# A shift applied as a bias after the projections, four rope tiles inside attention, and a PSUM copy on VectorE

### Which function is being tuned?

```python
shift1, scale1, gate1, shift2, scale2, gate2 = split(silu(c) @ mod_w + mod_b, 6)
h = rmsnorm(x, g_pre_mix) * (1.0 + scale1) + shift1
q, k, v, lx, lg = split(h @ w_in)                     # 512, 128, 128, 512, 512 columns
attn = latent_attention(rope_2d(q), rope_2d(k), v, k_ctx, v_ctx, sink)
#      prompts: context_attention(q, k, v, sink)
xc = centred_conv(lx, conv_w, conv_b)                 # 4 taps
lru = (scan_forward(xc) + scan_backward(xc)) * gelu(lg)   # gates r, i from xc
x = x + gate1 * rmsnorm(concat([attn, lru]) @ w_out, g_post_mix)
h2 = rmsnorm(x, g_pre_mlp) * (1.0 + scale2) + shift2
x = x + gate2 * rmsnorm(square(relu(h2 @ w_up)) @ w_down, g_post_mlp)
# outputs: x, k, v, last scan states
```

### What was edited?

- `hT` gets the scale only. The shift is multiplied by the projection weights on its own: `SHB` holds the shift as bf16 plus its rounding rest, 64 columns each, and one product with w_lx, w_lg, w_kv and w_q gives a bias. For lx and lg it is a column (`BIAS`), added in ScalarE's read of PSUM; for k, v and q it is a row (`ROWB`) that one more matmul with `ONES` adds to each tile.
- mod_w is loaded in the order 2, 3, w_lx, 0, 1, and its first piece no longer waits for the second half of x. The rope tables are loaded after w_lx.
- Rope tiles 6 to 9 move from ahead of attention to its steps 0, 2, 4 and 7. PSUM banks ahead of attention go round in 6, not 8.
- The steps of the LRU and of the mod_w pieces in attention are placed anew, and so are their loads.
- VectorE, not ScalarE, copies the transposed mix out of PSUM.

```diff
-MOD_BUF = [0, 1, 2, 3, 4, 5, 6, 7, 5, 6, 7, 5]
+MOD_BUF = [4, 8, 0, 1, 5, 4, 7, 6, 5, 6, 7, 5]
+ROPE = [(0, 0), (1, 0)] + [(th, jj) for th in range(2) for jj in range(1, 5)]
+RP_AT = {0: 6, 2: 7, 4: 8, 7: 9}
+RP_DVE = {t + 1: j for t, j in RP_AT.items()}
-NORM_AT = {LAST[m // 2] + 7 + 4 * (m % 2): m for m in range(16)}
+NORM_AT = {LAST[m // 2] + 6 + 4 * (m % 2): m for m in range(16)}
-MIXC_AT = {LAST[i] + 14: i for i in range(8)}
+MIXC_AT = {LAST[i] + 13: i for i in range(8)}
-LRU_AT = {"lx0": -24, "lx1": -22, "edges": -20, "conv0": -19, "tap0": -17, "tap1": -15, "tap2": -13, "xcb": -12,
-          "gate0": 0, "gate1": 2, "a0": 4, "a1": 5, "gate2": 5, "a2": 6, "gate3": 7, "sqrt": 9, "ux": 10, "u": 12, "scan0": 14, "scan1": 16, "sum": 17}
+BASE = {1: 6, 2: 32, 3: 46}
+LRU_AT = {'lx0': -23, 'lx1': -23, 'edges': -23, 'conv0': -22, 'tap0': -15, 'tap1': -13, 'tap2': -11, 'xcb': -22, 'gate0': 2, 'gate1': 2, 'a0': 3, 'a1': 6, 'gate2': 3, 'a2': 4, 'gate3': 6, 'sqrt': 9, 'ux': 10, 'u': 11, 'scan0': 16, 'scan1': 17, 'sum': 9}
-        STEPS[20 * (_c - 1) + 4 + _off].append((_what, _c))
+        STEPS[BASE[_c] + _off].append((_what, _c))
-MOD_AT = {2: 4, 4: 5, 20: 6, 26: 7, 34: 8, 40: 9, 48: 10, 54: 11}
+MOD_AT = {5: 4, 12: 5, 15: 6, 23: 7, 41: 8, 43: 9, 53: 10, 66: 11}
-BANK = {use: k % 8 for k, use in enumerate(PRE)}
+BANK = {use: (k + 2) % 6 for k, use in enumerate(PRE)}
...
+        def pe_bias_cols(pe, wt, b, col):
+            for m in range(4):
+                for k in range(8):
+                    ins = pe.matmul(bank(b)[:, col + 2 * m:col + 2 * m + 2], lhsT=wt[:, k, m * 128:(m + 1) * 128], rhs=SHB[:, k, 63:65], start=k == 0, stop=k == 7)
+            ins.then_inc(b_mm, 1)
+        def pe_bias_row(pe, wt, b, n):
+            for k in range(8):
+                ins = pe.matmul(bank(b)[:, 0:n], lhsT=SHB[:, k, :], rhs=wt[:, k, 0:n], start=k == 0, stop=k == 7)
+            ins.then_inc(b_mm, 1)
         def pe_rp(pe, j):
...
+            for k in range(8):
+                pe.matmul(out, lhsT=wt[:, k, col:col + 128], rhs=hT[:, k, th * 512:(th + 1) * 512], start=k == 0, stop=False)
+            pe.wait_ge(bias_ok, 2 if jj == 0 else 3)
+            pe.matmul(out, lhsT=ROWB[:, row:row + 128], rhs=ONES, start=False, stop=True).then_inc(rp_mm, 1)
...
-            for n in range(4):
+            for n in (2, 3):
                 pe_gemc(pe, n)
             for q in range(7, 16):
                 pe_xT(pe, q)
...
+            for n in (0, 1):
+                pe_gemc(pe, n)
+            pe.wait_ge(sh_ok, 3)
+            pe_bias_cols(pe, wlx, 7, 16)
             pe.wait_ge(d_wkv, 16)
-            pe.wait_ge(d_wq, 16)
-            for j in range(5):
+            pe_bias_row(pe, wkv, 6, 256)
+            pe.wait_ge(ones_ok, 1)
+            for j in range(2):
                 pe_rp(pe, j)
...
-            act.activation(out=LXB[c % 2][:, 2 * th:2 * th + 2, 2:258], in_=bank(BANK[("lx", 2 * c + th)]).rearrange("p (s n) -> p s n", s=2), func=AF.Copy).then_inc(lx_cp, 1)
+            act.activation(out=LXB[c % 2][:, 2 * th:2 * th + 2, 2:258], in_=bank(BANK[("lx", 2 * c + th)]).rearrange("p (s n) -> p s n", s=2), func=AF.Identity, bias=BIAS[:, c:c + 1]).then_inc(lx_cp, 1)
...
-            act.wait_ge(modc_ok, 3)
+            act.wait_ge(modc_ok, 2)
-                act.activation(out=hT[:, k, g * 512:(g + 1) * 512], in_=bank(q % 7), func=AF.Identity, scale=modc[:, 8 + k:9 + k], bias=modc[:, k:k + 1]).then_inc(a_hTa, 1)
+                act.activation(out=hT[:, k, g * 512:(g + 1) * 512], in_=bank(q % 7), func=AF.Copy, scale=modc[:, 8 + k:9 + k]).then_inc(a_hTa, 1)
...
-                if t in MIXC_AT:
-                    act.wait_ge(gemv_ok, 1)
-                    act_mixc(act, MIXC_AT[t])
...
+        def dve_mixc(dve, i):
+            dve.wait_ge(mixt_ok, i + 1)
+            dve.wait_ge(gemv_ok, 2)
+            dve.tensor_copy(out=mixT[:, 0:4, i * 128:(i + 1) * 128], in_=bank(4).bitcast(BF16)[:, 0:512].rearrange("p (c n) -> p c n", c=4)).then_inc(mixc_ok, 1)
...
-            pool.wait_ge(d_xa[1], 16)
-            for n in range(4):
-                pool_modw(pool, n)
+            pool.wait_ge(d_xa[0], 16)
+            pool_modw(pool, 2)
+            pool_modw(pool, 3)
             pool.dma_start(out=wlx.rearrange("p k n -> p (k n)"), in_=wlx_d).then_inc(d_wlx, 16)
+            pool_modw(pool, 0)
+            pool_modw(pool, 1)
```

More of the change, by code:

```diff
@@ L33 @@
 NVEC2 = 136
-MOD_BUF = [0, 1, 2, 3, 4, 5, 6, 7, 5, 6, 7, 5]
-MODW_USE = [1, 1, 1, 1, 1, 1, 1, 1, 2, 2, 2, 3]
+MOD_BUF = [4, 8, 0, 1, 5, 4, 7, 6, 5, 6, 7, 5]
+MODW_USE = [1, 1, 1, 1, 1, 2, 1, 1, 2, 2, 2, 3]
+ROPE = [(0, 0), (1, 0)] + [(th, jj) for th in range(2) for jj in range(1, 5)]
+ROPE_BUF = [0, 1, 2, 0, 1, 2, 3, 2, 3, 2]
+RP_AT = {0: 6, 2: 7, 4: 8, 7: 9}
+RP_DVE = {t + 1: j for t, j in RP_AT.items()}
+NORM_OFF = 6
+MIXT_OFF = 13
+MIXC_OFF = 13
 MB_IDX = {4: 0, 5: 1, 10: 2, 11: 3}
@@ L57 @@
 PV_AT = {LAST[m // 2] + 2 + 4 * (m % 2) + c: (m, c) for m in range(16) for c in range(4)}
-NORM_AT = {LAST[m // 2] + 7 + 4 * (m % 2): m for m in range(16)}
-MIXT_AT = {LAST[i] + 13: i for i in range(8)}
-MIXC_AT = {LAST[i] + 14: i for i in range(8)}
-NSTEP = NU + 15
-LRU_AT = {"lx0": -24, "lx1": -22, "edges": -20, "conv0": -19, "tap0": -17, "tap1": -15, "tap2": -13, "xcb": -12,
-          "gate0": 0, "gate1": 2, "a0": 4, "a1": 5, "gate2": 5, "a2": 6, "gate3": 7, "sqrt": 9, "ux": 10, "u": 12, "scan0": 14, "scan1": 16, "sum": 17}
+NORM_AT = {LAST[m // 2] + NORM_OFF + 4 * (m % 2): m for m in range(16)}
+MIXT_AT = {LAST[i] + MIXT_OFF: i for i in range(8)}
+MIXC_AT = {LAST[i] + MIXC_OFF: i for i in range(8)}
+NSTEP = NU + MIXC_OFF + 1
+BASE = {1: 6, 2: 32, 3: 46}
+LRU_AT = {'lx0': -23, 'lx1': -23, 'edges': -23, 'conv0': -22, 'tap0': -15, 'tap1': -13, 'tap2': -11, 'xcb': -22, 'gate0': 2, 'gate1': 2, 'a0': 3, 'a1': 6, 'gate2': 3, 'a2': 4, 'gate3': 6, 'sqrt': 9, 'ux': 10, 'u': 11, 'scan0': 16, 'scan1': 17, 'sum': 9}
 STEPS = [[] for _ in range(NSTEP)]
@@ L68 @@
     for _c in range(1 if _off >= 0 else 2, 4):
-        STEPS[20 * (_c - 1) + 4 + _off].append((_what, _c))
-MOD_AT = {2: 4, 4: 5, 20: 6, 26: 7, 34: 8, 40: 9, 48: 10, 54: 11}
[L73 to L77, removed]
+        STEPS[BASE[_c] + _off].append((_what, _c))
+MOD_AT = {5: 4, 12: 5, 15: 6, 23: 7, 41: 8, 43: 9, 53: 10, 66: 11}
+MOD_DVE = {t + 1: n for t, n in MOD_AT.items()}
+PRE = [("lx", n) for n in range(4)] + [("rp", j) for j in range(2)] + [("kv", t) for t in range(8)] + [("gate", n) for n in range(8)] + [("rp", j) for j in range(2, 6)] + [("lg", m) for m in range(8)]
 GEN = []
@@ L85 @@
             GEN.append(("lx", 2 * _c + int(_what[2])))
+    if _t in RP_AT:
+        GEN.append(("rp", RP_AT[_t]))
     if _t in MOD_AT:
@@ L89 @@
 S_BANK = [0, 1, 2, 5]
-BANK = {use: k % 8 for k, use in enumerate(PRE)}
+BANK = {use: (k + 2) % 6 for k, use in enumerate(PRE)}
 BANK.update({use: 6 + k % 2 for k, use in enumerate(GEN)})
-BEFORE = {b: a for a, b in zip(PRE, PRE[8:])}
+BEFORE = {b: a for a, b in zip(PRE, PRE[6:])}
 BEFORE.update({b: a for a, b in zip(GEN, GEN[2:])})
@@ L162, in build @@
         modc2 = sb("modc2", [128, 24], F32)
+        BIAS = sb("bias", [128, 8], F32)
         MBR0 = sb("MBR", [128, 512], F32)
@@ L203, in build @@
         KVS = [carve(XB, 48320 + 1024 * t, 1024, F32) for t in range(8)]
-        RPC = [carve(XB, 56512 + 4096 * i, 2048, F32) for i in range(2)] + [carve(XA, 28672, 2048, F32)]
-        RPS = [carve(XB, 58560 + 4096 * i, 2048, F32) for i in range(2)] + [carve(XA, 30720, 2048, F32)]
+        RPC = [carve(XB, 56512 + 4096 * i, 2048, F32) for i in range(2)] + [carve(XA, 28672, 2048, F32), RD[:, 6, :].bitcast(F32)]
+        RPS = [carve(XB, 58560 + 4096 * i, 2048, F32) for i in range(2)] + [carve(XA, 30720, 2048, F32), RD[:, 7, :].bitcast(F32)]
         PT = [carve(XB, 56512 + 1024 * i, 1024, BF16) for i in range(8)] + [carve(XA, 59904 + 1024 * i, 1024, BF16) for i in range(2)]
@@ L212, in build @@
         STG23 = STG[:, 2:4, :].bitcast(BF16).rearrange("p a n -> p (a n)")
-        MODW = [carve(XB, i * 8192, 8192, BF16) for i in range(4)] + [RDH[0], A32, A48, carve(XB, 48320, 8192, BF16)]
+        MODW = [carve(XB, i * 8192, 8192, BF16) for i in range(4)] + [RDH[0], A32, A48, carve(XB, 48320, 8192, BF16), RDH[1]]
+        ROWB = carve(XA, 58368, 1536, BF16)
+        ONES = carve(XA, 61952, 1024, BF16)
+        SHB = HB[:, 1, :].rearrange("p (k n) -> p k n", k=8)
         hT = RC
@@ L241, in build @@
         d_nst = sem("d_nst")
+        sh_ok, b_mm, bias_ok, ones_ok = (sem(n) for n in ("sh_ok", "b_mm", "bias_ok", "ones_ok"))
         silu_ok, silub_ok, gemc_ok, modc_ok, gemv_ok, modadd, mod_ok = (sem(n) for n in ("silu_ok", "silub_ok", "gemc_ok", "modc_ok", "gemv_ok", "modadd", "mod_ok"))
@@ L352, in pe_S @@
                 pe.wait_ge(p_ok, k - 2)
+            if k == 38:
+                pe.wait_ge(rp_out, 10)
             m, col, slot, ctx = UNITS[k]
@@ L439, in tensor_program @@
                 pe_gates(pe, 0, r)
```

(81 more changed lines are left out.)

77 lines of the change are left out of this document (36 added, 41 removed).

### What does the profiler show before the change?

How to read it: one execution, slowest core, us unless ns; L and a number is a source line. 1 busy time by engine, 2 the same in 40 slices (tenths; PEclk the granted TensorE clock), 3 DMA queues, 4 the chain that set the end, 5 groups by cost and what they waited for, 6 DMA issues and landing times.

```text
span 493.5 us, 6799 instructions; the slowest of 8 cores (488.7 to 493.5 us)
## 1 busy us (share of the span) xinstructions
PE 397.8 (81%) x2315; PEld 197.2 (40%) x2315; DVE 219.3 (44%) x304; ACT 214.1 (43%) x404; POOL 80.5 (16%) x76
## 2 busy tenths in 40 slices
PE   0231599988657587686988999999998999999995
PEld 0221547333224243343453644444443444444442
DVE  0320429997865863833877533334442101222222
ACT  4720323865877969743875433333331110011111
POOL 0240017795405121040001001010000000000000
PEclk9975599999859658659999999999999999999999
DMA  7999999800699995432999900999902022222121
GB/s 183 315 154 171 163 194 170 182 1 2 102 167 178 239 198 101 86 59 48 298 198 220 184 21 0 157 161 166 195 6 85 1 85 86 86 86 83 47 84 43
DMA packets 14097, 61.76 MB, mean 125 GB/s; under 512 B 2384, under 2 KB 4976, under 8 KB 9456
## 3 DMA queue, kind: packets, MB, share of 16 engines
q0 software_dynamic: 5728, 35.88, 44.0%
q1 hardware_dynamic: 8336, 25.45, 15.8%
HBM read 87.75 MB, written 9.45 MB: 197 GB/s over the span
## 4 chain that ended last, share of the span: by engine, by line
PE 67%; DMA 10%; ACT 9%; issue 6%; DVE 4%; POOL 3%; SPq 0%; ACTq 0%; DVEq 0%; POOLq 0%
PE ps L531 22%; PE ps L516 22%; DMA XB<-mod_w_p 6%; PE ps L319 6%; DMA RF<-x_p 3%; PE ps L394 3%; PE ps L357 2%; PE ps L363 1%; PE ps L377 1%; PE ps L435 1%; ACT RF L542 1%; PE ps L275 1%; ACT XB L569 1%; PE ps L314 1%; PE ps L347 1%
## 5 line engine op out<-in xcount | busy, mean ns | idle before, releaser
L531 PE MATMUL ps<-XB,XA 128*128 128x512 bf16 x512 | 110.7, 379 | 1.9 <-DVE XA L908 1.9
L531 PEld LDWEIGHTS ps<-XB,XA 128*128 128x128 bf16 x512 | 50.0, 98 | 62.5 <-issue 2.4
L908 DVE TENSOR_TENSOR XA<-STG 128x512 bf16<-128x512 f32 x64 | 44.2, 692 | 64.5 <-ACT STG L691 64.5
L691 ACT ACTIVATE STG<-ps 128x512 f32<-128x512 f32 x64 | 38.1, 598 | 69.5 <-PE ps L516 68.7
L516 PE MATMUL ps<-RC,RD 128*128 128x512 bf16 x256 | 55.6, 379 | 0.0
L319 PE MATMUL ps<-RC,XA 128*128 128x512 bf16 x208 | 46.1, 379 | 4.7 <-ACT XB L643 1.8
L918 DVE SCALAR_TENSOR_TENSOR STG<-ps,stat,RF 128x1024 f32<-128x1024 f32 x7 | 9.0, 1284 | 83.5 <-ACT stat L715 83.5
L711 ACT ACTIVATE STG<-ps 128x1024 bf16<-128x1024 f32 x7 | 7.2, 1025 | 87.9 <-PE ps L531 87.9
L357 PE MATMUL ps<-XA,XB 64*128 64x512 bf16 x76 | 19.3, 502 | 24.1 <-ACT RF L542 15.4
L516 PEld LDWEIGHTS ps<-RC,RD 128*128 128x128 bf16 x256 | 25.1, 98 | 30.2
L319 PEld LDWEIGHTS ps<-RC,XA 128*128 128x128 bf16 x208 | 20.0, 98 | 29.3 <-issue 6.3
(11 more groups left out here) (184 smaller groups left out, 595.8 us busy)
## 6 DMA issues: line engine op xcount, KB each, us to landing
XB<-w_down_p POOLq DMA_DIRECT2D x8, 1024.0 KB, 22.2
XB<-mod_w_p POOLq DMA_DIRECT2D x6, 1024.0 KB, 20.9
XA<-mod_w_p POOLq DMA_DIRECT2D x5, 1024.0 KB, 19.6
RD<-w_up_p POOLq DMA_DIRECT2D x4, 1024.0 KB, 18.0
STG<-x_scratch SPq DMA_DIRECT2D x8, 512.0 KB, 3.3
y<-STG SPq DMA_DIRECT2D x7, 512.0 KB, 2.6
STG<-x_p SPq DMA_DIRECT2D x1, 2048.0 KB, 11.1
RF<-x_p SPq DMA_DIRECT2D x1, 2048.0 KB, 17.2
```

Source lines behind the costliest of these rows:

```text
L531: ins = pe.matmul(PS[t % 4][:, hf * 512:(hf + 1) * 512], lhsT=actT[:, c, t * 128:(t + 1) * 128], rhs=wdn[:, c, hf * 512:(hf + 1) * 512], s ...
L691: act.activation(out=RL[n % 4], in_=bank(n % 4 if n < 12 else n % 8), func=AF.Relu).then_inc(f_relu, 1)
L908: dve.tensor_tensor(out=actT[:, c, th * 512:th * 512 + 512], in0=rl, in1=rl, op=ALU.mult).then_inc(f_act, 1)
```

### What were the times without the change?

| | us |
|---|---|
| time, median of 3 runs | 495.01 (494.81 to 495.36) |
| span of the profiled execution (slowest core) | 493.5 |
| spans of the eight cores | 488.7 to 493.5 |
| TensorE matmul busy | 397.8 (81%) |
| VectorE busy | 219.3 (44%) |
| ScalarE busy | 214.1 (43%) |
| GpSimd busy | 80.5 (16%) |

### Did it help?

The edit saved 0.95% of the run time.

| | before | after |
|---|---|---|
| time, median of 4 runs each (us) | 494.91 | 490.52 (489.43 to 490.61) |
| ratio after to before, 95% interval | | 0.9905 (0.9889 to 0.9921) |
| profiled execution, span of its slowest core (us) | 493.5 | 488.9 |

The kernel is 0.95% faster, 4.4 us. It was predicted at 485.5, a gain of 9.5 us. Some executions on other chips were disturbed on one die; the ratios and times here leave them out.

The account below looks back on a forecast made before the run. The prediction took the tail as unchanged matmuls, so the first output tile had to come earlier. From 495.0 us it took 11 us for attention's earlier start and added 1.5 inside attention: 485.5 us, range 479 to 491.5.

Parts of the forecast that it names:

- The head: Ahead of attention: with only two scale pieces ahead, input transposes drain some 15 us earlier, near 37; k, v, rope begin near 64.
- the 11 us by which attention starts earlier: Stage ahead of attention: six rope tiles needed instead of ten, so attention starts near 104, 11 us earlier.
- the sum: TensorE from 64 to attention: six rope tiles 10.5, k and v 7.0, eight lg tiles 14, gates 4, bias products 4 us.
- the step that failed: Inside attention: taking in four rope tiles while ScalarE loses eight copies was put at a net loss of 1 to 2 us.
- The price: Inside attention: four rope tiles cost 7 us of TensorE, which was busy 17.52 of 25 us; no engine taken as full.
- The copy: Inside attention: ScalarE loses eight copies of 0.61 us to VectorE.
- the strongest way to the other side: In attention: VectorE's one queue delays PV products and LRU chain; the last LRU tile's wait ends near 497 us; slower given 0.06.
- The tail keeps the rest: From the first output tile on: almost all matmuls, unchanged, so the remaining gain survives unless weight loads can't come forward.

### Why the gain was half of what was forecast

**The main cause of the measured gain** is that four rope tiles left the stage ahead of attention, together with the new head; neither gives the gain alone. With the tiles back ahead of attention the kernel took 494.49 us, a ratio of 0.9974 instead of 0.9905, and attention started at 113.0 instead of 105.5 us (middle core). With the tiles inside attention but the old head it took 494.01 us, 0.9977. Moving the tiles wins 7.5 us at the start of attention, and 5.6 of them are paid again inside it (107.9 against 102.3 us). That leaves 1.9 of the 4.0 us between the two kernels (3.4 by the ratios); the rest lies behind the first output tile, in part in the down-projection (below).

**Where the forecast gain went.** On the slowest cores of the two profiled executions the gain is 4.7 us and not 9.5. Attention started 9.6 us earlier and not 11 (1.4 us missing), it took 4.4 us more and not 1.5 (2.9 missing), the down-projection took 1.7 us more and not the same, and 1.1 us were won between the first output tile and the down-projection, which the forecast did not have.

**The head: nearly the right size, wrong credit.** The forecast was that hT comes some 15 us earlier since only two mod_w pieces stand ahead of it, and that k, v and rope begin near 64. That came out: the lx tiles ended at 49.1, some 20 us earlier, and rope began near 62. The forecast put the 11 us by which attention starts earlier down to that. The runs say otherwise: the bias with its loads but ten rope tiles ahead of attention measured 0.999 and started attention at 113.6, against 113.3 before. There two chains ended some 0.3 us apart on every core. One is TensorE's, with the bias products, one more matmul on each k, v and q tile, and ScalarE's gelu of the last lg tile behind it. The other is GpSimd's, with its additions for ten rope tiles. With the shift left out altogether TensorE was through its projections 4.1 us earlier (107.9 against 112.0 us), and yet attention started at 113.2, since TensorE then waited some 5.2 us for GpSimd. The new order spoils GpSimd's lead: it stood idle 8.39 us there between the second and the third tile. So with ten tiles a shorter chain on one of the two engines does not bring the start forward. With six tiles the old head started attention at 106.0 and the new one at 105.5. The size of the step (11 forecast, 9.6 measured between the slowest cores, 7.8 between the middle ones) came out nearly right, but by luck in part: the sum dropped four tiles and moved the head forward in one breath, and the 7 us of TensorE work in four tiles are most of it.

**Attention: the step that failed.** The forecast was a net loss of 1 to 2 us. It measured 4.4 us between the slowest cores (102.9 to 107.2), 4.5 us core by core and 5.3 us between the medians. The price was read from the stretch 160 to 185 us, where TensorE was busy 17.52 of 25 us and had room. The four tiles stand in the first eight steps, and there TensorE was busy 22.03 of 25 us with them while ScalarE fell from 21.63 to 14.67 us. On core 0 the thirteenth exp came 23.2 us after the first, and 15.8 us after it with the tiles ahead of attention. Part of these 7.4 us, not all, is made up later. The cost also hangs on what else stands on these steps: the same four tiles in the old attention made it 15.1 us longer (117.7), the kernel 2% slower. With the old head but the new attention around them it took 109.3 us. The likeliest reason is that mod_w pieces 4 and 5 moved from steps 2 and 4 to 5 and 12, but other steps, loads and the copy changed with them, so this is not shown.

**The copy.** The forecast counted the move of eight copies off ScalarE as a relief. With ScalarE copying again the kernel measured 0.985 (0.98 to 0.99) against 0.9905, and attention was 0.4 us shorter core by core: no relief is seen, and whether the move cost 1 to 2 us stays open. VectorE was busy 22.45 of 25 us at the end of attention, and the strongest way to the other side (VectorE's one queue and the last recurrence chunk) named the right place: that chunk does release the first output tile. But the wait for it was short: TensorE stood idle 0.27 to 0.81 us just before that tile. With the old steps of the recurrence no difference in time was seen either (0.9897, 0.985 to 0.9943).

**The tail.** "The tail keeps the rest" held except for one item. On the slowest core, and on two others of eight, the down-projection took 112.0 us and not 110.3; the kernel before had 110.3 on all eight. In the first 19 us of that stage the clock was granted at 0.91 there, and the loss sits in the first four of them (columns as in the tables of busy time above: us, PE, PEld, DVE, ACT, POOL, PEclk, DMA share, GB/s):

```profile
371.00:390.00 19.00, 19.00 (x81) 8.26 (x82) 1.34 (x2) 1.52 (x4) 0.00 (x0) 0.91 0.18 57
371.00:373.00 2.00, 2.00 (x6) 0.73 (x7) 0.00 (x0) 0.00 (x0) 0.00 (x0) 0.62 0.33 53
373.00:375.00 2.00, 2.00 (x6) 0.73 (x5) 0.00 (x0) 0.00 (x0) 0.00 (x0) 0.53 0.97 326
375.00:377.00 2.00, 2.00 (x11) 0.88 (x10) 0.00 (x0) 0.00 (x0) 0.00 (x0) 1.00 0.38 152
```

So for some 3.4 us the clock stood at its lower level, half the full speed, and then it was back. Ahead of the stage TensorE had worked at 1.00 and then stood idle for 2.05 us, waiting for VectorE. The 1.7 us sit on that core in that execution; with ScalarE copying no core had it, with the old recurrence steps two had, with the rope tiles ahead four. Each of these nine cores had been idle for 2.05 us or a hair more just before; eleven other cores of the same four kernels had the same idle time and no dip, and those with 1.90 us, all eight of the kernel before among them, had none. What decides between the nine and the eleven stays open.

**How the parts add up.** They don't. The new head with ten rope tiles ahead of attention and the old recurrence steps and copy measured 0.999; rope tiles inside with the new attention but the old head 0.9977; both 0.9905. What the head adds when six rope tiles are left ahead of attention (some 3.5 us by the times) is only half seen in the profiles, 1.8 us at the first output tile. Where the rest comes from stays open: in ten runs the old head's kernel spread from 491.85 to 496.65 us, and its profiled execution was one of the faster ones.

### What carries over to other kernels?

An earlier start of a stage on one engine is worth nothing while another engine's chain through the same stage ends it: count each engine's work there, not only that of the busiest, with what the new order adds to it, and look whether the order starves one in the middle. Work that is moved into a loop is priced from the steps where it is put, not from another stretch of the loop; what else stands on those steps counts as much (here the same four tiles went with an attention of 109.3 or of 117.7 us). Where a change has several parts, time the two main ones apart and together before crediting either.

### What did the runs show of the hardware?

VectorE and GpSimd hold each other up. In the kernel after, around 88 us (timeline; the two engines' lines of that stretch):

```profile
87.03 1.27 POOL L1019 TENSOR_TENSOR XA<-XA 128x512 bf16<-128x512 f32 x1
87.39 1.99 DVE L827 TENSOR_TENSOR XB<-XB 128x1024 f32<-128x1024 f32 x1
88.26 2.25 POOL L1016 TENSOR_TENSOR XB<-XB,XA 128x512 f32<-128x512 f32 x1
89.31 2.28 DVE L827 TENSOR_TENSOR STG<-STG 128x1024 f32<-128x1024 f32 x1
90.65 2.08 POOL L1019 TENSOR_TENSOR XA<-XB 128x512 bf16<-128x512 f32 x1
```

Alone the VectorE multiply takes 1.22 us and the GpSimd multiply 1.27. Here they take 0.8 to 1.1 us longer, and the ends fit turns: VectorE ends at 89.38, and GpSimd's next ends 1.13 later; then VectorE's ends 1.08 after GpSimd. This bears out the Trainium skill, "SBUF — State Buffer", section "SBUF: two separate sides": a VectorE instruction with two SBUF inputs and a GpSimd instruction that reads SBUF take a shared port pair in turns, each for the whole instruction. The trace agrees in kind: 1.99 and 2.28 us for the VectorE multiply and 2.25 for GpSimd's. It makes GpSimd's rope chain longer than its own 2.5 us a tile, up to 4.3 us.
